# First mixer of a two-block network: output-matrix powers on GpSimd, three input powers during the projection, scan and output projections in one block

**Profile.** The page is one execution under the profiler, slowest core; times in us unless marked ns, Lnnn a source line. Parts: engine busy times, 40 slices in busy tenths (PEclk is TensorE's granted clock), DMA queues, the critical chain, the costliest instruction groups (busy, mean ns, idle before and its releaser), DMA issues. The chain is left out here.

```text
span 3322.3 us, 60164 instructions
## 1 busy us (share of the span) xinstructions
PE 3073.0 (92%) x23855; PEld 2521.6 (76%) x23922; DVE 2201.1 (66%) x3106; ACT 1431.5 (43%) x1805; POOL 29.5 (1%) x32
## 2 busy tenths in 40 slices
PE   7787899999987789999979988999999999999997
PEld 6674799988886678998869877777777777777654
DVE  8765534555555675575549999777777777777654
ACT  4223434565652543363434445444444444444443
POOL 0000000000000020000000000000000000000000
PEclk9768899999998899999989999999999999999999
DMA  5214655544434433353645532655565655655664
GB/s 199 77 52 152 204 158 184 161 140 140 140 123 156 140 115 102 109 172 102 196 159 173 174 112 77 212 193 189 192 198 194 191 189 193 197 190 186 194 193 150
DMA packets 143950, 529.74 MB, mean 159 GB/s; under 512 B 16992, under 2 KB 17760, under 8 KB 142048
## 3 DMA queue, kind: packets, MB, share of 16 engines
q1 hardware_dynamic: 140400, 510.33, 47.5%
q10 hardware_dynamic: 3312, 15.92, 1.3%
HBM read 521.99 MB, written 4.19 MB: 158 GB/s over the span
## 5 line engine op out<-in xcount | busy, mean ns | idle before, releaser
L237 DVE TENSOR_TENSOR mem<-mem,rounded 128x1024 bf16<-128x1024 f32 x952 | 1155.2, 1227 | 759.4 <-ACT rounded L231 751.9
L231 ACT CAST rounded<-mem 128x1024 fp32r<-128x1024 f32 x952 | 993.4, 1047 | 1399.6 <-PE ps L264 337.2
L264 PE MATMUL ps<-rounded 128*128 128x256 f32 x3328 | 475.1, 292 | 49.8 <-DVE mem L237 42.5
L264 PEld LDWEIGHTS ps<-rounded 128*128 128x128 f32 x3328 | 423.4, 193 | 55.2 <-issue 24.7
L264 PE MATMUL ps<-rounded,mem 128*128 128x256 bf16 x3328 | 445.2, 279 | 0.0
L264 PE MATMUL ps<-mem,rounded 128*128 128x256 bf16 x3328 | 428.5, 276 | 13.7 <-DVE mem L237 13.7
L264 PEld LDWEIGHTS ps<-mem,rounded 128*128 128x128 bf16 x3328 | 319.3, 99 | 61.2 <-DVE mem L237 9.0
L264 PEld LDWEIGHTS ps<-rounded,mem 128*128 128x128 bf16 x3328 | 316.3, 98 | 61.7 <-issue 1.4
L2439 PE MATMUL ps<-rounded 128*128 128x512 f32 x1024 | 335.5, 441 | 2.7 <-DVE mem L2695 2.1
L2685 DVE TENSOR_TENSOR mem<-mem,ps 128x512 f32<-128x512 f32 x392 | 268.5, 685 | 66.9 <-PE ps L2439 60.0
L2439 PE MATMUL ps<-mem,rounded 128*128 128x512 bf16 x969 | 294.4, 381 | 3.7
(11 more groups left out here) (407 smaller groups left out, 2368.6 us busy)
## 6 DMA issues: line engine op xcount, KB each, us to landing
mem<-experts SPq DMA_DIRECT2D x512, 512.0 KB, 4.2
mem<-weights SPq DMA_DIRECT2D x440, 512.0 KB, 3.6
mem<-x_t SPq DMA_DIRECT2D x4, 512.0 KB, 9.9
mem<-x_rows SPq DMA_DIRECT2D x1, 2048.0 KB, 7.6
mem<-ln_g ACTq DMA_DIRECT2D x2, 1024.0 KB, 5.2
mem<-ln_b ACTq DMA_DIRECT2D x2, 1024.0 KB, 7.6
mem<-cmp_w_k ACTq DMA_DIRECT2D x4, 512.0 KB, 5.5
mem<-cmp_w_v ACTq DMA_DIRECT2D x4, 512.0 KB, 4.8
```

The costliest lines, as they stand in the source:

```text
L231: self.nc.scalar.copy(self.parts(c % SLOTS)[0], self.raw(c % RAW)).then_inc(self.high_done, 1)
L237: self.nc.vector.tensor_tensor(wl, self.raw(c % RAW), wh.bitcast(F32), ALU.subtract).then_inc(self.low_done, 1)
L264: mm = self.nc.tensor.matmul(self.ps[:, bank, half * 256:half * 256 + 256], a, b, start=(part == 0 and n == 0), stop=(part == PIECES - 1 a ...
```

**Starting point.**

| Stretch or share | before |
|---|---|
| median of 3 runs | 3329.63 us |
| profiled execution, its time | 3324.11 us |
| its span | 3322.3 us |
| busy share PE, DVE, ACT, POOL | 92%, 66%, 43%, 1% |
| first 1024-column turn for input power 3 (DVE) starts | 126.85 us |
| `turn(3)` on PE starts | 134.43 us |
| `sums(0)` | 138.62 us, takes 11.74 |
| output powers, DVE | 134.40 to 164.6 us |
| `kernels` | 157.20 us, takes 5.86 |
| copies of the kernels, ACT | 168.39 us, takes 4.78 |
| `sums(1)` | 173.31 us, takes 13.93 |
| `direct(0)`, `outputs(0)` | 187.18 us, takes 17.33; 204.43 us, takes 9.48 |
| `direct(1)`, `outputs(1)` | 213.84 us, takes 9.14; 222.92 us, takes 7.15 |
| gated projection starts | 238.16 us |
| output projection starts | 272.06 us |
| DVE busy in 50:75, 75:100, 100:125 | 23.29, 21.25, 14.25 us |
| granted clock in 125:150, 150:175, 175:200, 200:225 | 0.69, 0.64, 0.50, 0.81 |

**Reference program.**

```python
def s5_mixer(x, w_in, lam_re, lam_im, log_dt, b_re, b_im, c_re, c_im, d_skip, w_glu, b_glu, w_out):
    u, z = jnp.split(x @ w_in, 2, axis=-1)            # x 256 x 2048, u and z 256 x 1024
    dt = jnp.exp(log_dt)[:, None]
    mag = jnp.exp(lr * dt); ar = mag * jnp.cos(li * dt); ai = mag * jnp.sin(li * dt)
    ...                                               # bbar = B scaled by (a - 1) / lambda
    bu_r = jnp.einsum('lbgc,gpc->lbgp', ug, bbar_r)   # 64 groups of 16 channels, 64 states
    bu_i = jnp.einsum('lbgc,gpc->lbgp', ug, bbar_i)
    _, _, h_r, h_i = lax.associative_scan(_complex_linear_combine, (ar, ai, bu_r, bu_i), axis=0)
    y = einsum(c_re, h_r) - einsum(c_im, h_i) + d_skip * u
    g = jax.nn.gelu(y)
    y = g * jax.nn.sigmoid(g @ w_glu + b_glu)
    return (y * jax.nn.silu(z)) @ w_out
```

**Modification.** The powers 1 to 4 of the output matrix are made on GpSimd from the moment the factors are there. The input powers 2 and 3 are made on VectorE during the projection (power 2 in a buffer of its own), and the last transposes and copies stand earlier in the queues. The two blocks are one: the x rows and the weight pieces are requested after the last scan unit's states, and gelu, gate and their splits work on halves of the channels, so that each projection waits for a half.

```diff
+    b_power = [bb, b2, k.at(S5_M0, 2048), b2]
 ...
             k.stream(sp, AT_GLU)
+            sp.wait_ge(h_ready, 4)
+            sp.dma_start(rows, ins["x_rows"]).then_inc(xs, 16)
+            k.stream(sp, AT_KV)
 ...
-                if t == 4:
+                if t == 3:
                     turned_out(0)
+                if t == 5:
+                    turned_out(1)
                 if t == 6:
-                    turned_out(1)
-            turned_out(2)
+                    turned_out(2)
             turned_out(3)
 ...
+            more(3)
+            act.wait_ge(s_sum, 2)
+            nc.scalar.activation(sz, z, ACT.Silu).then_inc(z_done, 1)
             for h in range(2):
                 act.wait_ge(y_sum, 2 * h + 2)
 ...
+                nc.scalar.copy(half(gel_parts[0], h), half(gel, h)).then_inc(g_high, 1)
+                if h == 0:
+                    more(3)
 ...
-            k.multiply(pe, AT_A_IN + 6, 2, xT, "channel")
+            k.multiply(pe, AT_A_IN + 6, 1, xT, "channel")
             turn(2)
+            k.multiply(pe, AT_A_IN + 7, 1, xT, "channel")
             turn(3)
 ...
+            pe.wait_ge(gelu_done, 2)
+            gated_pieces(AT_GLU, N_GLU, gel_parts, g_low, True)
+            gated_pieces(AT_A_OUT, N_A_OUT, yy_parts, y_low, False)
+        @block.gpsimd
+        def _(pool):
+            g = k.stepper(pool, k.gstep)
+            tt = nc.gpsimd.tensor_tensor
 ...
+            def turn_conjugate(out, src, re, im):
+                spread = lambda name: q[name].unsqueeze(2).to_broadcast([P, 32, 32])
+                (o_r, o_n), (s_r, s_n) = ((r3(a[:, 0:1024]), r3(a[:, 1024:])) for a in (out, src))
+                g(tt(o_r, s_r, spread(re), ALU.mult))
+                g(tt(t3, s_n, spread(im), ALU.mult))
+                g(tt(o_r, o_r, t3, ALU.add))
+                g(tt(o_n, s_n, spread(re), ALU.mult))
+                g(tt(t3, s_r, spread(im), ALU.mult))
+                g(tt(o_n, o_n, t3, ALU.subtract), c_powers)
+            pool.wait_ge(factors, 1)
+            pool.wait_ge(bc_in, 64)
+            pool.wait_ge(negated, 1)
+            for d in range(1, STEP + 1):
+                n = "" if d == 1 else str(d)
+                turn_conjugate(ct[d], ct[0], "ar" + n, "ai" + n)
 ...
             turn_by(b2, bb, "ar", "ai", powers)
-            low(2)
+            low(3)
+            turn_by(b_power[2], bb, "ar2", "ai2", powers)
+            low(3)
 ...
-            low(3)
+            low(2)
+            v(nc.vector.tensor_copy(flat(q["wc"]), order(q["m4"])))
             dve.wait_ge(turned, 8)
-            turn_by(b2, bb, "ar2", "ai2", powers)
+            turn_by(b2, bb, "ar3", "ai3", powers)
             low(PIECES * N_A_IN)
-            dve.wait_ge(turned, 12)
-            turn_by(b2, bb, "ar3", "ai3", powers)
-            for d in range(1, STEP + 1):
-                n = "" if d == 1 else str(d)
-                turn_conjugate(ct[d], ct[0], "ar" + n, "ai" + n)
 ...
+            dve.wait_ge(c_powers, STEP)
             unit(0, 0)
             skip(0)
             unit(0, 1)
             skip(1)
+            more(3)
             unit(1, 0)
             unit(1, 1)
 ...
+            for h in range(2):
+                dve.wait_ge(g_high, h + 1)
+                tt(half(gel_parts[1], h), half(gel, h), half(gel_parts[0], h).bitcast(F32), ALU.subtract).then_inc(g_low, 1)
+                more(3 if h == 0 else 2)
```

More of the change, by code:

```diff
@@ L465, with s5_mixer @@
 S5_GEL, S5_H0, S5_SMALL = 13312, 37888, 38912
-def s5_mixer_states(k):
+S5_GLOW, S5_YLOW, S5_SZ = S5_BT + 4096, S5_BT + 5120, S5_BT + 6144
+def s5_mixer(k):
     nc, ps, ins = k.nc, k.ps, k.ins
@@ L485, in s5_mixer_states @@
     cos3, sin3 = (k.at(o, 2048).rearrange("p (i t) -> p i t", t=NG) for o in (S5_COS, S5_SIN))
-    tmp = k.at(S5_TMP, 1024)
+    tmp, pool_tmp = k.at(S5_TMP, 1024), k.at(S5_H0, 1024)
+    b_power = [bb, b2, k.at(S5_M0, 2048), b2]
     small = k.at(S5_SMALL, 64)
-    k.s5 = dict(small=small)
+    z = uz[:, 2048:]
+    sig, yy, sz = k.at(25600, 2048), k.at(27648, 2048), k.at(S5_SZ, 2048)
+    gel_parts, yy_parts = k.split_x(S5_GLOW, 0, 2048), k.split_x(S5_YLOW, 2048, 2048)
+    rows, dst = k.at(8192, 4096), k.at(12288, 4096)
+    xs, z_done, g_high, g_low, sig_done, y_done, y_high, y_low = (k.sem(n) for n in (
+        "x_rows z_silu g_high g_low sigmoids y_gated y_high y_low").split())
+    G0, A0, N_GA = PIECES * AT_GLU, PIECES * AT_A_OUT, PIECES * (N_GLU + N_A_OUT)
+    half = lambda a, h: a[:, 1024 * h:1024 * h + 1024]
     x_in = [k.sem(f"x_landed_{n}") for n in range(PIECES)]
@@ L491, in s5_mixer_states @@
     loaded, consts, bc_in, skip_in = (k.sem(n) for n in "s5_params consts_landed s5_matrices s5_channels".split())
-    dt_ready, angle, trig, negated = (k.sem(n) for n in "dt_ready angle_ready trig_ready c_negated".split())
+    dt_ready, angle, trig, negated, factors = (k.sem(n) for n in (
+        "dt_ready angle_ready trig_ready c_negated factors_ready").split())
     powers, turned, b_copied, c_powers = (k.sem(n) for n in "b_powers b_turned b_copied c_powers".split())
@@ L573, in _, with more @@
                     nc.scalar.copy(dst, src).then_inc(m_copied, 1)
+            ahead = iter(range(G0, G0 + N_GA))
+            def more(n):
+                for _, c in zip(range(n), ahead):
+                    k.high(act, c)
+            more(3)
+            act.wait_ge(s_sum, 2)
+            nc.scalar.activation(sz, z, ACT.Silu).then_inc(z_done, 1)
             for h in range(2):
@@ L580, in _ @@
                     nc.scalar.activation(dst, src, ACT.Gelu_apprx_tanh).then_inc(gelu_done, 1)
-            act.wait_ge(gelu_done, 4)
+                act.wait_ge(gelu_done, 2 * h + 2)
+                nc.scalar.copy(half(gel_parts[0], h), half(gel, h)).then_inc(g_high, 1)
+                if h == 0:
+                    more(3)
+            for n in range(N_GLU):
+                more(4 if n == 0 else 2)
+                t = AT_GLU + n
+                act.wait_ge(k.multiplied, PIECES * (t + 1))
+                for sub in range(4):
+                    j = 4 * n + sub
+                    last = nc.scalar.activation(sig[:, j * T:(j + 1) * T],
+                                                ps[:, t % BANKS + 3 * (sub // 2), (sub % 2) * T:(sub % 2) * T + T],
+                                               ACT.Sigmoid, bias=small[:, 8 + j:9 + j])
+                    last.then_inc(k.bank_free if sub == 3 else sig_done, 1)
+                act.wait_ge(y_done, n + 1)
+                nc.scalar.copy(half(yy_parts[0], n), half(yy, n)).then_inc(y_high, 1)
+            more(N_GA)
         @block.tensor
@@ L585, in turn @@
             def turn(l):
-                src = (bb, b2)[min(l, 1)]
+                src = b_power[l]
                 if l == 0:
@@ L648, in outputs, with gated_pieces @@
                 mm.then_inc(y_sum, 1)
+            def gated_pieces(first, n, parts, low, glu):
+                for t in range(first, first + n):
+                    pe.wait_ge(k.bank_free, t + 1)
+                    for part in range(PIECES):
+                        piece = PIECES * t + part
+                        pe.wait_ge(k.low_done, piece + 1)
+                        pe.wait_ge(low, 1 + part // 2)
+                        for i, kk, sub in itertools.product(range(3), range(ECH // PIECES), range(4 if glu else 2)):
+                            c = part * (ECH // PIECES) + kk
+                            if glu:
+                                out = ps[:, t % BANKS + 3 * (sub // 2), (sub % 2) * T:(sub % 2) * T + T]
+                                a, b = channel_products(k.parts(piece % SLOTS), parts,
+                                                        slice(kk * 512 + sub * P, kk * 512 + sub * P + P),
+                                                        slice(c * T, (c + 1) * T))[i]
+                            else:
+                                out = ps[:, t % BANKS + 3 * sub, :]
+                                a, b = token_products(k.parts(piece % SLOTS), parts, slice(kk * 512, (kk + 1) * 512),
+                                                      slice(c * T + sub * P, c * T + sub * P + P))[i]
+                            mm = nc.tensor.matmul(out, a, b, start=(c == 0 and i == 0 and (not glu or sub % 2 == 0)),
+                                                  stop=(c == ECH - 1 and i == 2 and (not glu or sub % 2 == 1)),
+                                                  skip_group_check=True)
+                        mm.then_inc(k.multiplied, 1)
             k.multiply(pe, AT_A_IN, 4, xT, "channel", ready=x_low)
@@ L669, in _ @@
                     outputs(h, sp)
+            pe.wait_ge(gelu_done, 2)
[5 more added lines that the diff above has]
+            tt = nc.gpsimd.tensor_tensor
+            r3 = lambda a: a.rearrange("p (i c) -> p i c", c=32)
+            t3 = r3(pool_tmp)
+            def turn_conjugate(out, src, re, im):
[13 more added lines that the diff above has]
```

(57 more changed lines are left out.)

**Outcome.** New time over old: 0.9968, so close to no change.

The changed kernel took 3318.24 us (median of 5 runs, 3312.13 to 3322.56) against 3329.14 for the kernel before: ratio 0.9968, 95% interval 0.9955 to 0.9981, or 10.9 us less.

What follows compares the result with a forecast made beforehand. VectorE was taken to set the pace ahead of the block states, then to alternate with TensorE. About 30 us gained against first sums some 22 us later gave -8 us: 3321 us, range 3302 to 3345.

Steps and rivals of the forecast that it cites:

- the delay of the first sums: Ahead of the first group sums: GpSimd's hold on VectorE makes them start some 22 us later.
- The hold of GpSimd on VectorE: Beside the projection: each of 24 GpSimd operations holds VectorE 1.2 to 1.6 us, 29 to 38 us in all.
- VectorE's idle time as a cushion: From 45 to 134 us: VectorE, 73 us busy, has only about 16 us idle to swallow the hold.
- the reorder: Input powers turned earlier, during the projection: gives a few us back.
- From the first sums to the last output: Stretch of 91.5 us, forecast at 70, or 80 if the slow clock stays: a gain of 12 to 21 us.
- VectorE's 30 us of output powers: 24 output-power operations on VectorE at 1.226 us each, about 30 us, said to lie on the path.
- The one block: Ahead of the two output projections: one block and halves hide most of the 8.1 and 9.2 us waits, 11 to 17 us.
- The strongest other side: GpSimd holds VectorE for its whole operation: 60 us, first sums 45 us later, about 3345 us; chance of slower 0.32.

Runs made afterwards that it cites:

- the second timing: The unedited changed kernel timed again beside the experiments, against the kernel before: 3313.82 us against 3326.84, ratio 0.9969.

**Why the prediction was right, and which terms were off.**

Eight microseconds less were forecast, and 10.9 were measured (13.0 in the second timing). The direction was right, and so was the cause of the loss, GpSimd and VectorE holding each other. Two large terms, the delay of the first sums and the worth of the one block, were each too small, and the step by which VectorE's idle time would soften the hold was wrong. That these misses cancel in the sum is luck.

**The main cause.** The kernel is only slightly faster because a gain of about 29 us from making scan and projections one block and one of about 9 us from turning the input powers earlier stand against a loss of 25 us from making the output powers on GpSimd. With the powers put back on VectorE the kernel took 3288.75 us against 3313.82 for the changed kernel beside it; with the two blocks put back it took 3343.00. The loss comes from GpSimd and VectorE holding each other: with memsets in the place of GpSimd's 24 operations VectorE's operations went back from 2.82 and 3.25 us to 1.23, the first sums started at 128.9 us instead of 171.3, and the kernel took 3273.04 us. The Trainium skill, on the page "SBUF — State Buffer", section "Who interferes with whom", says that a VectorE instruction with two inputs in SBUF contends with a GpSimd instruction that reads SBUF, and not with one that only writes it. The trace agrees: 2.82 us beside GpSimd's multiplies, 1.23 beside its memsets.

**The hold of GpSimd on VectorE: named, but too small.** It was scaled from a hold of 0.3 to 0.4 us beside a GpSimd operation of 254 elements to 1.2 to 1.6 us at 1024, 29 to 38 us in all. Measured were 1.59 us beside a multiply, the upper reading, and 2.03 beside an add or subtract, 41.7 us together. The one row used for the scale was a multiply, and a third of the operations are adds and subtracts.

**VectorE's idle time as a cushion: wrong.** The prediction let 16 us of VectorE's idle time between 45 and 134 us soften the hold, expected a few us back from turning the input powers earlier, and had the first sums come 22 us later. They came 32.7 us later. The 22 does not follow from its own terms: 29 to 38 less 16 is 13 to 22, and the few us of the reorder would come off that. Nor could the idle time be spent twice. In the kernel before VectorE was idle for 18.4 us of that stretch, and 9.6 of them were waits for TensorE's transposes, which had to be done with a buffer of the input powers before VectorE could write the next power into it:

```profile
DVE mem L735 <- PE ps L595: 9.6, 2, 8.2
```

The reorder, with a buffer of its own for power 2, took this wait away and so gave 9.7 us (138.62 to 128.92 with memsets on GpSimd). After it VectorE waited only 3.0 us from 45 to 125 us in the kernel with memsets, so next to nothing was left to soften the hold, and it came through whole, 42.4 us.

**From the first sums to the last output: right.** 70 us at the quick clock or 80 at the slow one were forecast for a stretch of 91.5 us. The changed kernel took 78.4 in one profiled execution and 71.4 in another.

**VectorE's 30 us of output powers: only half of them on the path.** The prediction called them all on the path, but put only 12 to 21 us for the stretch that they delay into its sum. With the powers back on VectorE and everything else kept, 15.7 us separate the kernel from one where they cost nothing. The other half is covered by TensorE's own work: it waited only 3.25 us for the powers, and 10.1 instead of 5.0 for the copies behind them.

**The one block: 11 to 17 us forecast, 29.2 measured** (3343.00 less 3313.82), 23.3 of it in the trace up to the next stage. Only the two waits had been counted, and not in full (8.1 and 9.2 us in the kernel before). What was missed is that TensorE comes out of both of these waits of 8 to 9 us at the lower clock, 0.50 granted: its first group of matmuls behind both waits takes 2.05 to 2.08 us, and 1.21 and 1.17 where there is no wait, about 5 us in all. Some 6 us of the 29.2 lie behind the mixer, and their cause isn't shown.

**The strongest other side**, a hold for the whole length of GpSimd's operation (2.5 us each, 60 us in all, 3345 us), did not come at this price, but its mechanism is closer to the rows than its price. VectorE's held operation ends 1.07 to 1.09 us after GpSimd's (52.53 after 51.44, 55.86 after 54.79), which is nearly its own 1.23, so it does wait until GpSimd's is all but over. GpSimd's span of 2.77 us holds the other wait, its own for VectorE. Without that GpSimd's multiply is shorter than the 2.5 us scaled up from a small operation: beside 32-column operations it took 1.91 and 1.97.

**What to carry to other kernels.**

Before work goes to GpSimd, look whether both engines would read two operands from SBUF at that time: here 24 operations of 1.2 us taken off VectorE cost it about 42 us of waiting, and even four of its 32-column operations paid 1.6 to 2.2 us each. Price what the engine's work is worth on the path first, by a kernel in which it costs nothing (here 15.7 us of 30), and then the offload. When parts of a change act in one stage, time each part alone: this one hid a loss of 25 us behind a gain of 38.

**What the runs showed that was not expected.**

GpSimd and VectorE alternate. While both have two-operand work of 1024 columns, neither does two operations in a row, and short operations of VectorE are held as long, so the delay goes mostly by the number of operations. Two things do not fit a strict rule. A copy of 32 columns with one operand was held too (1.54 us, 0.19 in the kernel with memsets), and one of the short two-operand operations went through at its own 0.21 us:

```profile
104.00 1.54 DVE L869 COPY mem<-mem 128x32 f32<-128x32 f32 x1
...
110.06 1.97 POOL L754 TENSOR_TENSOR mem<-mem 128x1024 f32<-128x1024 f32 x1
110.07 0.21 DVE L879 TENSOR_TENSOR mem<-mem 128x32 f32<-128x32 f32 x1
110.31 1.78 DVE L880 TENSOR_TENSOR mem<-mem 128x32 f32<-128x32 f32 x1
```

Two-operand work also takes longer on GpSimd than on VectorE where little stands in its way: its multiplies of 1024 columns beside short VectorE operations took 1.91 and 1.97 us, against 1.23 on VectorE. By the Trainium skill, "GPSIMD Engine Reference", section "3.1 Elementwise — side-by-side cycle accounting", an add of 2048 fp32 elements takes 4497 ns on GpSimd, by halves an estimate of 2.25 us here. The trace is near it: the least hampered subtract of the changed kernel took 2.34 us.

The clock of TensorE can differ between two executions of one kernel at the same place. The windows of the first trace of the changed kernel, and under them those of the second (us, busy PE, PEld, DVE, ACT, POOL, then the granted clock, the DMA share and GB/s):

```profile
175.00:180.00 5.00, 5.00 (x100) 5.00 (x100) 1.26 (x1) 0.00 (x0) 0.00 (x0) 0.50 0.01 3
180.00:185.00 5.00, 5.00 (x100) 4.81 (x100) 1.57 (x2) 0.00 (x0) 0.00 (x0) 0.50 0.02 3
```

```profile
175.00:180.00 5.00, 5.00 (x183) 4.93 (x183) 2.41 (x3) 0.00 (x0) 0.00 (x0) 1.00 0.03 7
```

Both executions had TensorE fully busy from 165 to 170 us, paused it for 0.9 us ahead of the sums, and then one ran them at 1.2 GHz (0.50) in 11.98 us and the other at 2.4 GHz (1.00) in 7.37. What decides it isn't shown by these runs. It is worth most of the 7.2 us between these two traces in the mixer, and the runs of the changed kernel range over 10 to 12.5 us, so a difference of 11 us needs several runs, and single traces of two kernels should be compared stage by stage.
